# Turning the raw residual by column half, with gain and root put in later, in layers three and four

### What is the reference?

```python
for i in range(DEPTH):                      # layers three and four
    h = rms_norm_2(x, norm1_g[i])           # x * rsqrt(mean(x*x) + EPS) * g
    mix, q_mem = gmlp_mixer(h, ...) if i % 2 == 0 else mla_mixer(h, positions, ...)
    mem_out = memory_attention(q_mem, mem_k, mem_v, mem_qn_g[i], mem_kn_g[i])
    x = x + concatenate([mix, mem_out]) @ w_out
    x = x + hierarchical_moe(rms_norm_2(x, norm2_g[i]), ...)
# hierarchical_moe: softmax over 4 groups, the best one; the 2 best of its 8 experts;
# sum over experts of gate_e * ((silu(t @ w_gate_e) * (t @ w_up_e)) @ w_down_e)
```

### Which lines change?

In layers three and four the transposes read the residual X itself, in two column halves: the first half is turned in the middle of the last weight unit of the mixer, the second in the middle of the logit products (before layer four, after each half of the experts' sum). The channel gain, now a column per block (GC), is put in when a turned or gathered PSUM bank is evacuated, with one instruction for each block of 128 channels. The reciprocal root per token is put in at the logits together with the bias, at the silu (its scale), in the gates, and in layer four at the evacuation of the input products. The router's weights are loaded and split earlier. Gates gain two columns that carry the root. In the experts of layers three and four the weights of the gates and the table are computed after the low parts of the gathered tokens instead of before. Some statistics and splits change places.

```diff
@@ -701,12 +716,18 @@
                     unit_by_token((0, 1), lambda c: c, True, False,
                                   mid=lambda: turn(("h1", L), X, DC, [dve_ready.at(("ln1", L))], groups=(2, 3), banks=H1_BANKS))
                     pe.wait_ge(*turn_lo.at((("h1", L), 3)))
+                else:
+                    pe.wait_ge(*turn_lo.at((("h1", L), 1)))
                 pe.wait_ge(*dve_ready.at(("rw", L)))
                 claim(6, 7)
+                h_at = H_AT[L]
                 for c in range(DC):
-                    pe.matmul(BK[6][0:2 * N, 0:T], RWHL[:, c, 0:2 * N], TH[:, c, :], start=c == 0, stop=False,
+                    if c == 4 and L >= DEPTH:
+                        turn(("h1", L), X, DC, [dve_ready.at(("mixed", L, 1))], groups=(2, 3), banks=(4, 5, 4, 5))
+                        pe.wait_ge(*turn_lo.at((("h1", L), 3)))
+                    pe.matmul(BK[6][0:2 * N, 0:T], RWHL[:, c, 0:2 * N], TH[:, h_at + c, :], start=c == 0, stop=False,
                               skip_group_check=True)
-                    ins = pe.matmul(BK[6][0:N, 0:T], RWHL[:, c, 0:N], TL[:, c, :], start=False, stop=c == DC - 1,
+                    ins = pe.matmul(BK[6][0:N, 0:T], RWHL[:, c, 0:N], TL[:, h_at + c, :], start=False, stop=c == DC - 1,
                                     skip_group_check=True)
                 ins.then_inc(*small_ready.tick(("logits", L)))
...
@@ -848,11 +869,14 @@
                         before = (p, e - 1) if e else (p - 1, E - 1)
                         if (p, e) == (0, 0):
                             pe.wait_ge(*xl_ready.at((L, 3)))
+                        if (p, e) == (0, 1) and L >= DEPTH:
+                            gates()
                         claim(6 + e % 2)
                         up(e, 0, (XH3, XL3), cols)
                         if (p, e) == (0, 1):
                             key_row()
-                            gates()
+                            if L < DEPTH:
+                                gates()
                         if (p, e) == (0, 0):
                             pe.wait_ge(*xl_ready.at((L, 7)))
                         else:
...
@@ -1259,17 +1283,18 @@
             for b in (0, 2):
                 unit_by_token((b, b + 1), lambda c: c, False, False)
             pe.wait_ge(*turn_lo.at((("mixed_b", 2), 1)))
+            def first_half_turned(L):
+                return lambda: turn(("h1", L), X, DC, [dve_ready.at(("mixed", L, 0))], groups=(0, 1), banks=(4, 5, 4, 5))
             for b in (0, 2):
-                unit_by_token((b, b + 1), lambda c: 4 + c, False, True)
+                unit_by_token((b, b + 1), lambda c: 4 + c, False, True, mid=first_half_turned(2) if b else None)
                 owner[b] = owner[b + 1] = dve_ready.at(("mixed", 2, b // 2))
-            turn(("h1", 2), Y, DC, [dve_ready.at(("norm2", 2))])
-            pe.wait_ge(*turn_lo.at((("h1", 2), 3)))
             experts(2)
 
 
-            turn(("n1", 3), Y, DC, [dve_ready.at(("norm1", 3))])
-            pe.wait_ge(*turn_lo.at((("n1", 3), 3)))
-            strip((0, 1), (evac_a.at("z_kv"), evac_d.at("z_kv")), w=320)
+            turn(("n1", 3), X, DC, [dve_ready.at(("moe_a", 2))], groups=(0, 1))
+            turn(("n1", 3), X, DC, [dve_ready.at(("moe_out", 2))], groups=(2, 3))
+            pe.wait_ge(*turn_lo.at((("n1", 3), 1)))
+            strip((0, 1), (evac_a.at("z_kv"), evac_d.at("z_kv")), lambda: pe.wait_ge(*turn_lo.at((("n1", 3), 3))), w=320)
             strip((2, 3), (evac_a.at("z_q"), evac_d.at("z_q")))
             turn("ckv", ZB[:, :, 512:768], 2, [dve_ready.at("ckv")], banks=(4,))
             strip((0, 1), (evac_a.at("z_m"), evac_d.at("z_m")))
@@ -1399,10 +1424,8 @@
             turn(("heads_b", 3), CATH[:, :, 512:1024], 4, [heads_taken.at((mla, 3))], banks=(5, 7))
             pe.wait_ge(*turn_lo.at((("heads_b", 3), 1)))
             for b in (0, 2):
-                unit_by_token((b, b + 1), lambda c: c, False, True)
+                unit_by_token((b, b + 1), lambda c: c, False, True, mid=first_half_turned(3) if b else None)
                 owner[b] = owner[b + 1] = dve_ready.at(("mixed", 3, b // 2))
-            turn(("h1", 3), Y, DC, [dve_ready.at(("norm2", 3))])
-            pe.wait_ge(*turn_lo.at((("h1", 3), 3)))
             experts(3)
...
@@ -1430,6 +1453,20 @@
                                    BK[banks[g % len(banks)]][:, :].rearrange("p (c t) -> p c t", c=2), ACT.Copy, scale=scale)\
                        .then_inc(*turn_hi.tick((key, g)))
 
+            def turn_raw(key, groups, base, gain, banks):
+
+                for g in groups:
+                    act.wait_ge(*turned.at((key, g)))
+                    for i in range(2):
+                        c = 2 * g + i
+                        ins = act.activation(TH[:, base + c, :], BK[banks[g]][:, i * T:i * T + T], ACT.Copy,
+                                             scale=GC[:, gain + c:gain + c + 1])
+                    ins.then_inc(*turn_hi.tick((key, g)))
+
+            def route_high(L):
+                act.wait_ge(*params_in["route"].at(L))
+                act.activation(RWHL[:, :, 0:NR[L]], RW[:, :, 0:NR[L]], ACT.Copy).then_inc(*act_ready.tick(("rwh", L)))
+
             def used(first, j):
 
...
-                E, N = EPG[L], NR[L]
+                E, N, W = EPG[L], NR[L], GW[L]
                 turns = E * 3 // TURN
 
-                src = X if L < DEPTH else Y
                 if L >= DEPTH:
-                    act.wait_ge(*dve_ready.at(("norm2", L)))
-                    act.wait_ge(*params_in["route"].at(L))
-                    act.activation(RWHL[:, :, 0:N], RW[:, :, 0:N], ACT.Copy).then_inc(*act_ready.tick(("rwh", L)))
-                    turn(("h1", L), DC, TH)
-                    split()
+                    for half in range(2):
+                        turn_raw(("h1", L), (2 * half, 2 * half + 1), H_AT[L], GAIN[L], (4, 5, 4, 5))
+                        act.wait_ge(*dve_ready.at(("mixed", L, half)))
+                        a = slice(512 * half, 512 * half + 512)
+                        act.activation(HH[:, :, a], X[:, :, a], ACT.Copy).then_inc(*act_ready.tick(("hh", L, half)))
+                    root(("n2", L), 2)
+                    act.wait_ge(*small_ready.at(("logits", L)))
+                    act.activation(LGT[0:2 * N, :], BK[6][0:2 * N, 0:T], ACT.Copy).then_inc(*act_ready.tick(("logits", L)))
                 else:
                     split()
                     turn(("h1", L), DC, TH, banks=H1_BANKS, groups=(2, 3))
                     act.wait_ge(*dve_ready.at(("ln1", L)))
-                act.activation(HH[:, :, :], src[:, :, :], ACT.Copy).then_inc(*act_ready.tick(("hh", L)))
-                act.wait_ge(*small_ready.at(("logits", L)))
-                act.activation(LGT[0:2 * N, :], BK[6][0:2 * N, 0:T], ACT.Identity, bias=RB[0:2 * N, 0:1])\
-                   .then_inc(*act_ready.tick(("logits", L)))
+                    act.activation(HH[:, :, :], X[:, :, :], ACT.Copy).then_inc(*act_ready.tick(("hh", L)))
+                    act.wait_ge(*small_ready.at(("logits", L)))
+                    act.activation(LGT[0:2 * N, :], BK[6][0:2 * N, 0:T], ACT.Identity, bias=RB[0:2 * N, 0:1])\
+                       .then_inc(*act_ready.tick(("logits", L)))
                 if L < DEPTH:
                     split()
                 act.wait_ge(*dve_ready.at(("diffs", L)))
                 act.activation(r1[:, :, 0:4], r2[:, :, 0:4], ACT.Exp).then_inc(*act_ready.tick(("exp4", L)))
                 if L >= DEPTH:
-                    act.wait_ge(*dve_ready.at(("diff2", L)))
-                    act.activation(v[1][:, :], v[0][:, :], ACT.Exp).then_inc(*act_ready.tick(("exp2", L)))
+                    split()
...
                 for c, b in enumerate(GATHER):
                     act.wait_ge(*gathered.at((L, c)))
-                    act.activation(XH3[:, c, :], BK[b][:, 0:3 * P], ACT.Copy).then_inc(*xh_ready.tick((L, c)))
+                    act.activation(XH3[:, c, :], BK[b][:, 0:3 * P], ACT.Copy, scale=gain(c)).then_inc(*xh_ready.tick((L, c)))
                 if L < DEPTH:
                     sigmoid(1)
                     split()
-                def silu(p, e, back):
+                else:
+                    act.wait_ge(*dve_ready.at(("diff2", L)))
+                    act.activation(v[1][:, :], v[0][:, :], ACT.Exp).then_inc(*act_ready.tick(("exp2", L)))
+                def silu(p, e, back, by=1.0):
 
                     act.wait_ge(unit_used, s.count(back))
-                    act.activation(SIL[:, :], BK[6 + e % 2][:, 0:256], ACT.Silu).then_inc(*m.silu.tick())
+                    act.activation(SIL[:, :], BK[6 + e % 2][:, 0:256], ACT.Silu, scale=by).then_inc(*m.silu.tick())
+
+                def root3(p):
+                    return 1.0 if L < DEPTH else GS3[:, W * p + 8:W * p + 9]
+                root1 = 1.0 if L < DEPTH else GS[:, 8:9]
 
                 def high(p, e):
...
@@ -1543,8 +1593,13 @@
 
                 def high_x(q, g, done, p):
```

(190 more changed lines are left out.)

79 lines of the change are left out of this document (43 added, 36 removed).

### Where does the old version spend its time?

How to read it: one execution, slowest core, us unless ns; L and a number is a source line. 1 busy time by engine, 2 the same in 40 slices (tenths; PEclk the granted TensorE clock), 3 DMA queues, 4 the chain that set the end, 5 groups by cost and what they waited for, 6 DMA issues and landing times.

```text
span 1624.9 us, 21333 instructions
## 1 busy us (share of the span) xinstructions
PE 1523.2 (94%) x7238; PEld 1246.8 (77%) x7238; DVE 1317.0 (81%) x1945; ACT 1030.2 (63%) x1499; POOL 94.5 (6%) x185
## 2 busy tenths in 40 slices
PE   6999999979999999989969999999799879999998
PEld 4877877858878778768758888888687667888886
DVE  5768899887778998866678899888885668999897
ACT  3554677745646777556437777777575447777775
POOL 4002000030032000000200000000000200000000
PEclk9999999989999999999979999999899979999999
DMA  8534699965447999745628999999442419999996
GB/s 274 175 110 149 196 339 345 328 215 179 132 135 239 298 355 329 252 146 169 194 66 272 360 359 359 361 323 352 154 156 77 129 51 311 357 361 357 361 334 231
DMA packets 307456, 401.80 MB, mean 247 GB/s; under 512 B 16028, under 2 KB 220540, under 8 KB 307092
## 3 DMA queue, kind: packets, MB, share of 16 engines
q1 hardware_dynamic: 298500, 382.00, 71.1%
q0 software_dynamic: 8848, 18.43, 4.0%
HBM read 399.33 MB, written 1.05 MB: 246 GB/s over the span
## 4 chain that ended last, share of the span: by engine, by line
PE 77%; DVE 16%; ACT 3%; issue 2%; DMA 1%; DVEq 0%; ACTq 0%; SPq 0%; POOLq 0%
PE bank L633 21%; PE bank L635 21%; PE bank L634 21%; DVE w_lo_at L1986 5%; PE bank L650 2%; PE bank L775 1%; PE bank L802 1%; ACT w_hi_at L1423 1%; PE bank L940 1%; DVE uc_at L2504 1%; DVE y_at L2069 1%; DVE t_lo_at L1998 1%; DVE x_at L2361 1%; DMA raw_at<-in_moe_w_dram 1%; DVE x_at L2016 1%
## 5 line engine op out<-in xcount | busy, mean ns | idle before, releaser
L1986 DVE TENSOR_TENSOR w_lo_at<-raw_at,w_hi_at 128x1024 fp32r<-128x1024 f32 (+1 forms) x730 | 853.8, 1212 | 100.3 <-ACT w_hi_at L1423 90.7
L1423 ACT ACTIVATE w_hi_at<-raw_at 128x1024 fp32r<-128x1024 f32 (+1 forms) x730 | 726.6, 1046 | 163.9 <-PE bank L635 78.3
L633 PE MATMUL bank<-w_hi_at,xs_hi_at 128*128 128x512 f32 x800 | 324.6, 406 | 9.1 <-DVE xs_lo_at L2228 5.6
L635 PE MATMUL bank<-w_hi_at,xs_lo_at 128*128 128x512 f32 x800 | 315.9, 395 | 0.0
L634 PE MATMUL bank<-w_lo_at,xs_hi_at 128*128 128x512 f32 x800 | 313.6, 392 | 0.0
L633 PE MATMUL bank<-w_hi_at,t_hi_at 128*128 128x512 f32 (+3 forms) x528 | 209.6, 397 | 14.9 <-DVE t_lo_at L1998 10.5
L635 PE MATMUL bank<-w_hi_at,t_lo_at 128*128 128x512 f32 (+3 forms) x528 | 202.5, 384 | 0.0
L634 PE MATMUL bank<-w_lo_at,t_hi_at 128*128 128x512 f32 (+3 forms) x528 | 202.3, 383 | 0.0
L633 PEld LDWEIGHTS bank<-w_hi_at,xs_hi_at 128*128 128x128 f32 x800 | 151.1, 189 | 40.7 <-issue 8.2
L635 PEld LDWEIGHTS bank<-w_hi_at,xs_lo_at 128*128 128x128 f32 x800 | 151.2, 189 | 34.9
L634 PEld LDWEIGHTS bank<-w_lo_at,xs_hi_at 128*128 128x128 f32 x800 | 151.8, 190 | 30.6
(11 more groups left out here) (505 smaller groups left out, 1735.7 us busy)
## 6 DMA issues: line engine op xcount, KB each, us to landing
raw_at<-in_moe_w_dram SPq DMA_DIRECT2D x192, 512.0 KB, 5.6
raw_at<-in_moe_w_gate_dram SPq DMA_DIRECT2D x128, 512.0 KB, 5.8
raw_at<-in_moe_w_up_dram SPq DMA_DIRECT2D x128, 512.0 KB, 7.6
raw_at<-in_moe_w_down_dram SPq DMA_DIRECT2D x128, 512.0 KB, 6.1
raw_at<-in_w_in_dram SPq DMA_DIRECT2D x40, 512.0 KB, 5.4
raw_at<-in_a_w_in_dram SPq DMA_DIRECT2D x20, 512.0 KB, 4.6
raw_at<-in_w_out_dram SPq DMA_DIRECT2D x16, 512.0 KB, 4.3
raw_at<-in_ple_wg_dram SPq DMA_DIRECT2D x16, 512.0 KB, 5.9
```

The source lines that it names most:

```text
L633: pe.matmul(out, ah, bh, start=start, stop=False, skip_group_check=loose)
L635: return pe.matmul(out, al, bh, start=False, stop=stop, skip_group_check=loose)
L1423: act.activation(WH[:, s.part(), a], RAW[:, s.slot(), a], ACT.Copy).then_inc(hi_half[i], 1)
L1986: dve.tensor_tensor(WL[:, s.part(), a], RAW[:, s.slot(), a], WH[:, s.part(), a].bitcast(F32), ALU.subtract).then_inc(split_half[i], 1)
```

### What were the times without the change?

| | |
|---|---|
| median of 3 runs | 1623.67 us (1622.61 to 1625.95) |
| profiled execution | 1627.03 us, span 1624.9 us |
| TensorE (PE) busy | 1523.2 us, 94% |
| VectorE (DVE) busy | 1317.0 us, 81% |
| ScalarE (ACT) busy | 1030.2 us, 63% |
| DMA | 401.80 MB, mean 247 GB/s |
| chain that ended last | PE 77%, DVE 16%, ACT 3%, issue 2%, DMA 1% |

### What was expected?

The prediction took TensorE (94% busy) to set the end, with idle time at three seams. 17 us at the expert seams plus 4 into layer four minus 2 given back is 19 off 1623.7: about 1605 us, 8 times in 10 between 1596 and 1614.

### Faster or slower?

The edit saved 1.2% of the run time.

The changed kernel takes 1607.51 us, median of 4 runs (1603.32 to 1612.7), against 1624.81 us (1622.61 to 1627.63, 4 runs). The ratio, taken over the runs, is 0.9883 with a 95% interval of 0.9853 to 0.9913, so 14 to 24 us less; the two medians are 17.3 us apart. The profiled execution has a span of 1610.9 us, 14.0 less than before; it is the slowest of the four (1612.7 us).

The account below looks back on a forecast made before the run.

Parts of the forecast that it names:

- 8.4 us at each of the two seams into the experts: Seams into the experts of layers three and four: earlier logits and the ended low-half wait save 8.4 us each, 17 in all.
- The logits arrive 5.8 us earlier: Behind layer three's mixer: with the norm off the path, logits reach VectorE near 826.5 instead of 832.21, 5.8 us earlier.
- The forecast stall in the last unit: Mixer's last weight unit: TensorE waits 2.3 us, as the fifth weight split stands ahead of the first residual add.
- Weights and table move behind the low halves, which ends the wait of 2.6 us: Gather at the expert seams: low halves made before weights and table, so TensorE's wait of 2.6 us at each ends.
- I count 4 us: Seam into layer four: transposes no longer wait 7.84 us, but VectorE still has splits, statistics and angles; 4 us gained.
- Give back about 2 us: Pass loop and gates: evacuating each gathered block in four pieces, and the wider gates, cost about 2 us.
- The way to the other side: Last-unit stall, gates needed by the first silu and VectorE's longer layer-four work outweigh the hidden norm: 1630 us; slower 0.04.

### Why was the prediction right, and where its terms were not?

The prediction was 1605 us with a range of 1596 to 1614; the kernel takes 1607.5 us instead of 1624.8. Main cause: at the two seams into the experts TensorE no longer stands idle for VectorE's norm and weights. In the traces these seams are 8.6 and 7.9 us shorter, 16.5 of the 17.8 us gained behind the start of the first one. It has two parts of about the same size: with the root put back before the turn at both seams the kernel took 1613.9 us, with only the old order of weights and table 1614.2, and with both undone 1625.6, no longer different from the kernel before (1626.2 in that session).

- "8.4 us at each of the two seams into the experts": right in sum (8.6 and 7.9), wrong in its parts. Up to the gather of the tokens, where the hidden norm counts (forecast 5.8), the seams are 3.4 and 4.4 us shorter; behind it, where the order counts (forecast 2.6), 5.2 and 3.6. Over both seams the first term was 3.8 us too large and the second 3.6 too small. That the sum came out so close is luck to this extent.
- "The logits arrive 5.8 us earlier": mis-sized (and its own figures, 832.21 less 826.5, give 5.7). They came 3.6 and 4.6 us earlier, once the shift that the trace has ahead of each seam is taken out. The last add came 4.8 and 3.2 us later by that count, from it to the logits it is 8.5 and 9.2 us instead of 16.9 and 17.0. The forecast stall in the last unit (2.3 us) was there, 2.08 us at both seams, and so was 1.1 us of transposes. Not forecast: at the first seam TensorE's granted clock fell after the stall. The same part of the last unit at both seams, in windows of the kernel after:

```profile
819.40:823.90 4.50, 4.50 (x16) 3.53 (x15) 2.09 (x5) 2.38 (x5) 0.00 (x0) 0.62 0.59 204
...
1289.60:1292.60 3.00, 3.00 (x17) 2.45 (x16) 2.17 (x5) 2.39 (x5) 0.00 (x0) 1.00 0.94 324
```

  Each row has the stretch, its length, the busy times of PE, PEld, DVE, ACT and POOL, and then the granted clock, here 0.62 and 1.00 (1.00 is 2.4 GHz, 0.50 is 1.2 GHz, a value between them a mix of both in time), the DMA share and GB/s. The first seam took 6.9 us from the first turn to the second, the other 5.3.
- "Weights and table move behind the low halves, which ends the wait of 2.6 us": the wait ended (0.4 us in all), but the term was too small. The new order alone in the kernel before shortens the seams by 4.6 and 2.4 us (kernel 1620.2 instead of 1624.6), and undoing it in the changed kernel costs 4.8 and 3.2. In layer three the rest is mostly the clock: from the first product to the turn of the gated product it was 1.00 (847 to 857), and 0.87 before (849 to 862), where eight products a little behind the wait of 2.59 us follow at 0.42 us instead of 0.23, about 1.5 us in all. Such a fall came behind three of the six waits of 2.5 to 3.9 us at this place in the traces of the kernel before and of two variants with the old order, and at none of the ten seams into the experts in the five kernels with the new order. In layer four the gather's own products went to the fast spacing sooner too, 2.7 us after their start (1308.02 to 1310.75) against 5.6 (1319.32 to 1324.92). That is not shown to come from the change: where only a split in the mixer of layer four was moved, they took 5.0 us.
- "I count 4 us" for the seam into layer four: about right. It is 2.2 us in the profile, and 3.1 to 5.1 in five variants that hold the new seam. Layer four's products start 9.6 us earlier, counted from the evacuation behind the last down product of layer three's experts, and 6.5 us are given back until the keys' turn (72.5 us from the first product to there, 66.0 before). With the root put back at the expert seams, and the same wait of 3.3 us for a weight split here, the granted clock stayed at 1.00 and the stretch was 69.7 us: so about 3.7 of the 6.5 us are VectorE's, and the other 2.8 go with the clock. With that split ahead of the angles, the wait stood at the next turn, 3.30 us, and the stretch took 71.1 us: VectorE's work, which is not less, sets it.
- "Give back about 2 us" for the evacuation in pieces in the pass loop: not seen as such. From the turn of the first gated product to the evacuation behind the last down product in layer three it is 274.2 us after, 273.3 before, and 274.9 in the kernel before with the new order alone; layer four's rest is 0.9 us longer (284.6), where the old code has 281.9 and 283.7 and the variants of the new 282.5 to 284.0. The pieces may cost elsewhere: with the root and the order put back, from the turn to the gather it is 1.0 and 1.6 us more than before. No kernel isolates this.
- The way to the other side (stall, late gates, and VectorE's work ahead of layer four outweigh the norm, 1630 us): two of its three parts were real, stalls of 2 x 2.1 us and a wait of 3.3 us, but the norm outweighed them; for the gated product TensorE waited 0.3 and 0.5 us only, less than the 0.8 before at each.

The Trainium skill, "TensorE: Matmul & The Clock Gate", section "HAM oscillation — how this bites in real kernels", says that waits between bursts of products drop TensorE to its slow clock and that the products behind pay for it. The traces agree in part: the clock was 0.62 behind a wait of 2.08 us at one seam, and 0.50 behind the wait of 3.3 us in layer four, after 1.00 ahead of both; but behind the same wait of 2.08 us at the other seam it stayed at 1.00.

### What carries over to other kernels?

A norm whose root is a factor per token can be put in behind the products, so that statistics and root run beside TensorE; count what then holds the raw data, here the split ahead of the first add. Where one engine feeds the critical one, what it computes first matters as much as what it computes: putting off weights and table that are needed later was worth as much as hiding the norm (6.7 and 6.4 us when undone). A wait in the profile is worth its length only if the engine that is waited for has slack after it: of two waits of 2.1 us that were removed, one gave 1.5 us and the other nothing beyond the spread, and a wait of 3.3 us came back at the next turn, because VectorE's work up to there was not less.

### What did the runs show of the hardware?

The same wait before the same instructions did not always cost the same. In the last unit of the mixers TensorE waits 2.08 us; from the first turn to the second it then took 6.87 and 5.28 us in the changed kernel (layers three and four), 6.87 and 5.29 with the old order of the weights, and 6.87 and 6.86 with the split ahead of the angles. The 1.6 us are the granted clock: 0.62 against 1.00. The Trainium skill, "TensorE: Matmul & The Clock Gate", section "What's actually happening", says that the count of slow products at a kernel's start differs between its runs. Here, in the middle of a kernel, the times differ in the same way between places and kernels with the same instructions.

In layer four the wait of 3.34 us for a split is followed by 5.4 us at the low level (1.2 GHz of 1.2 and 2.4), where the kernel before, without a wait there, has 1.00 (1152 to 1218). With the root put back at the expert seams the same wait, 3.32 us, left the clock at 1.00. The windows of the kernel after:

```profile
1138.00:1151.00 13.00, 12.46 (x72) 11.46 (x72) 11.91 (x35) 9.98 (x14) 0.00 (x0) 1.00 0.48 163
1151.00:1154.60 3.60, 0.30 (x2) 0.00 (x0) 3.07 (x11) 0.00 (x0) 0.00 (x0) 0.91 0.00 0
1154.60:1160.00 5.40, 5.37 (x13) 4.25 (x14) 4.97 (x8) 2.75 (x10) 0.00 (x0) 0.50 0.56 185
```

A change of ScalarE's table costs 1.28 us each time, also on the way to the root (828.60 to 829.88, between the last copy of the tokens and the root). The Trainium skill, "ScalarE: Activation LUTs", section "What ACT_TABLE_LOAD costs", gives about 1283 ns for the load, and this trace agrees. To each switch it adds about 1380 ns of drain; here the load began 0.02 us behind the copy's end and the root 0.02 us behind the load's, so this trace shows no such drain.
